# Interleaving token blocks and modulation chunks in the opening of a transformer layer, with the squares summed over channel tiles on VectorE

**Profiler page.** The page is one execution under the profiler, slowest core; times in us unless marked ns, Lnnn a source line. Parts: engine busy times, 40 slices in busy tenths (PEclk is TensorE's granted clock), DMA queues, the critical chain, the costliest instruction groups (busy, mean ns, idle before and its releaser), DMA issues. The chain is left out here.

```text
span 2397.9 us, 27356 instructions; the slowest of 8 cores (2382.4 to 2397.9 us)
## 1 busy us (share of the span) xinstructions
PE 2059.5 (86%) x11317; PEld 1719.2 (72%) x11317; DVE 1132.2 (47%) x1813; ACT 692.0 (29%) x1080; POOL 209.9 (9%) x164
## 2 busy tenths in 40 slices
PE   4899999999999999966896998634999999984686
PEld 1488888888888888835775887414888888873565
DVE  3354443444344344463102464586445554544675
ACT  3331111111111211152213112443444444333454
POOL 0000000000000000034000000043312312101000
PEclk9999999999999999988988998666999999996799
DMA  7331122223112221101113212000000000008783
GB/s 232 132 106 53 62 88 80 64 69 106 61 63 88 80 71 62 53 27 62 44 35 108 68 47 103 1 0 0 1 1 1 1 1 6 1 1 284 276 290 114
DMA packets 43258, 176.40 MB, mean 74 GB/s; under 512 B 6112, under 2 KB 9984, under 8 KB 35712
## 3 DMA queue, kind: packets, MB, share of 16 engines
q1 hardware_dynamic: 43136, 174.66, 21.7%
HBM read 169.10 MB, written 5.54 MB: 73 GB/s over the span
## 5 line engine op out<-in xcount | busy, mean ns | idle before, releaser
L165 PE MATMUL ffn_ps<-h_lo,ffn_w_hi 128*128 128x512 f32 (+1 forms) x1056 | 374.5, 355 | 3.1 <-DVE ffn_w_lo L620 3.1
L166 PE MATMUL ffn_ps<-h_hi,ffn_w_lo 128*128 128x512 f32 (+1 forms) x1056 | 374.3, 354 | 0.0
L167 PE MATMUL ffn_ps<-h_hi,ffn_w_hi 128*128 128x512 f32 (+1 forms) x1056 | 374.1, 354 | 0.0
L1565 ACT CAST sc_inverse<-sc_ps 128x512 fp32r<-128x512 f32 (+1 forms) x364 | 178.2, 567 | 154.3 <-PE sc_ps L1464 154.3
L165 PEld LDWEIGHTS ffn_ps<-h_lo,ffn_w_hi 128*128 128x128 f32 x1056 | 200.1, 189 | 31.1 <-DVE ffn_w_lo L620 3.4
L166 PEld LDWEIGHTS ffn_ps<-h_hi,ffn_w_lo 128*128 128x128 f32 x1056 | 200.2, 190 | 27.7
L167 PEld LDWEIGHTS ffn_ps<-h_hi,ffn_w_hi 128*128 128x128 f32 x1056 | 200.0, 189 | 27.8
L682 DVE SCALAR_TENSOR_TENSOR first<-ffn_ps,gate,first 128x512 f32<-128x512 f32 (+1 forms) x264 | 170.5, 660 | 92.5 <-PE ffn_ps L167 92.5
L669 DVE TENSOR_TENSOR ffn_a_whole<-ffn_a_whole,ffn_ps 128x512 f32<-128x512 f32 (+1 forms) x66 | 39.5, 599 | 355.6 <-PE ffn_ps L167 354.3
L165 PE MATMUL ffn_ps<-ffn_a_lo,ffn_w_hi 128*128 128x512 f32 (+1 forms) x528 | 187.9, 356 | 5.8 <-DVE first L682 5.8
L166 PE MATMUL ffn_ps<-ffn_a_hi,ffn_w_lo 128*128 128x512 f32 (+1 forms) x528 | 187.0, 354 | 0.0
(11 more groups left out here) (399 smaller groups left out, 4181.6 us busy)
## 6 DMA issues: line engine op xcount, KB each, us to landing
ffn_raw<-in_w_ffn_dram SPq DMA_DIRECT2D x66, 512.0 KB, 4.6
first<-in_w_gu_dram SPq DMA_DIRECT2D x17, 1024.0 KB, 5.8
ffn_ada_w<-in_w_ada_late_dram SPq DMA_DIRECT2D x32, 512.0 KB, 3.7
row<-in_w_ada_late_dram SPq DMA_DIRECT2D x32, 512.0 KB, 3.7
ada_ada_w<-in_w_ada_dram SPq DMA_DIRECT2D x6, 2048.0 KB, 14.6
projection_raw<-in_w_rw_dram SPq DMA_DIRECT2D x15, 512.0 KB, 4.5
first<-in_w_gate_dram SPq DMA_DIRECT2D x6, 1024.0 KB, 18.4
first<-in_w_down_dram SPq DMA_DIRECT2D x6, 1024.0 KB, 6.6
```

The source lines that it names most:

```text
L165: pe.matmul(out, whi, alo, start=start, stop=False)
L166: pe.matmul(out, wlo, ahi, start=False, stop=False)
L167: return pe.matmul(out, whi, ahi, start=False, stop=stop)
L1565: act.copy(*inverses(u, l)).then_inc(t_copied[u], 1)
```

**Starting point.**

- median of 3 runs: 2400.24 us
- the profiled execution, its own time: 2399.88 us
- its span on the slowest core (core 4): 2397.9 us
- spans of the 8 cores: 2382.4 to 2397.9 us
- PE, DVE, ACT busy, share of the span: 86%, 47%, 29%
- core 4, 0 to 110 us: PE, DVE, ACT busy: 71.42, 32.64, 31.15 us
- core 4, 50 to 60 us: PE busy, granted clock: 0.58 us, 0.55

**Computes.**

```python
mod_x = (jax.nn.silu(c) @ w_ada[l] + b_ada[l]).reshape(B, N_MOD, D_MODEL).transpose(1, 0, 2)[:, :, None, :]
mod_c = (jax.nn.silu(c_ctx) @ w_ada[l] + b_ada[l]).reshape(N_MOD, D_MODEL)

def rmsnorm(x, g):
    y = x * lax.rsqrt(jnp.mean(x * x, axis=-1, keepdims=True) + NORM_EPS)
    return y * g

def modulated_norm(x, g, mod, i):
    return rmsnorm(x, g) * (1 + mod[i + 1]) + mod[i]

x = x + 0.5 * mod_x[2] * swiglu(modulated_norm(x, norm_ffn1[l], mod_x, 0), ffn1_wg[l], ffn1_wu[l], ffn1_wd[l])
xc = xc + 0.5 * mod_c[2] * swiglu(modulated_norm(xc, norm_ffn1[l], mod_c, 0), ffn1_wg[l], ffn1_wu[l], ffn1_wd[l])
```

**Change tried.** The load queue takes chunk 0, token block 0, chunk 1, blocks 1 and 2, then chunks 2 to 5. The squares get four buffers in place of two. VectorE adds the eight tiles of squares of a block into one sum, and TensorE sums that over the partitions with one matmul by ones per block in place of eight. The sums and the ones lie in room that the high parts of the normed tokens take over later. The programs of TensorE, VectorE and ScalarE run chunks and blocks in turn; the transposes of a chunk's rows stand one or more chunks behind its matmuls.

```diff
--- before.py
+++ after.py
@@ -224,7 +224,8 @@
             dve.tensor_copy(k.switch[:], k.core[:, s0:s0 + NO + 1])
 
 
-def opening(nc, k, hi, lo, xn, ahead):
+def opening(nc, k, hi, lo, xn, spare, ahead):
+
 
 
     COLS = BANK
@@ -236,26 +237,39 @@
         w = ph.sb("ada_w", [P, RING, KT, COLS])
         sc = ph.sb("silu_c", [P, KT, P])
         rows = ph.sb("mod_rows", [P, 2, COLS])
-        sq = h = ph.sb("squares", [P, 2, COLS])
+        SQ = 4
+        sq = ph.sb("squares", [P, SQ, COLS])
+
+        h, total = sq[:, 0:2], spare[:, 0]
         ms, rstd = k.row[:, 0:BANK], k.row[:, BANK:2 * BANK]
-        ones = ph.sb("ones", [P, P])
+        ones = spare[:, 1, 0:P]
         ps = ph.psum(4 + NB)
         loaded = [ph.sem(f"ada_loaded{s}") for s in range(RING)]
         x_loaded = [ph.sem(f"x_loaded{b}") for b in range(NB)]
-        (zeroed, silu_ready, rows_ready, rows_copied, turned, evicted, ones_ready, sq_ready, sq_used, ms_step, inv_ready,
-         rstd_ready, xn_ready, mod_ready, h_ready, hi_ready, lo_ready) = ph.sems(
-            "zeroed silu_ready rows_ready rows_copied turned evicted ones_ready sq_ready sq_used ms_step inv_ready "
-            "rstd_ready xn_ready mod_ready h_ready hi_ready lo_ready")
+        (zeroed, silu_ready, rows_ready, rows_copied, turned, evicted, ones_ready, sq_ready, sq_added, ms_step, mean_ready,
+         inv_ready, rstd_ready, xn_ready, mod_ready, h_ready, hi_ready, lo_ready) = ph.sems(
+            "zeroed silu_ready rows_ready rows_copied turned evicted ones_ready sq_ready sq_added ms_step mean_ready "
+            "inv_ready rstd_ready xn_ready mod_ready h_ready hi_ready lo_ready")
         block = ph.block()
 
         @block.sync
         def _(sp):
-            for b, (t0, tn, v) in enumerate(BLOCKS):
+            def tokens(b):
+                t0, tn, v = BLOCKS[b]
                 sp.dma_start(k.x[:, :, t0:t0 + tn], k.d_x[:, :, t0:t0 + tn]).then_inc(x_loaded[b], 16)
-            for i in range(N):
+
+            def chunk(i):
                 if i >= RING:
                     sp.wait_ge(rows_ready, i - RING + 1)
                 sp.dma_start(w[:, i % RING], k.d_w_ada[i]).then_inc(loaded[i % RING], 16)
+
+            chunk(0)
+            tokens(0)
+            chunk(1)
+            for b in range(1, NB):
+                tokens(b)
+            for i in range(2, N):
+                chunk(i)
             ahead.load(sp)
 
         @block.gpsimd
@@ -275,20 +289,33 @@
             act.wait_ge(zeroed, 1)
             act.activation(sc[:, :, 0:2].rearrange("p t v -> p v t"),
                            k.par[:, c0:c0 + 2 * KT].rearrange("p (v t) -> p v t", v=2), ACT.Silu).then_inc(silu_ready, 1)
-            for b, (t0, tn, v) in enumerate(BLOCKS):
+
+            def squares(b):
+                t0, tn, v = BLOCKS[b]
                 act.wait_ge(x_loaded[b], 16)
                 for kt in range(KT):
                     i = b * KT + kt
-                    if i >= 2:
-                        act.wait_ge(sq_used, i - 1)
-                    act.activation(sq[:, i % 2, 0:tn], k.x[:, kt, t0:t0 + tn], ACT.Square).then_inc(sq_ready, 1)
-            for b, (t0, tn, v) in enumerate(BLOCKS):
+                    if i >= SQ:
+                        act.wait_ge(sq_added, i - SQ + 1)
+                    act.activation(sq[:, i % SQ, 0:tn], k.x[:, kt, t0:t0 + tn], ACT.Square).then_inc(sq_ready, 1)
+
+            def root(b):
+                t0, tn, v = BLOCKS[b]
                 act.wait_ge(inv_ready, b + 1)
                 if b:
                     act.wait_ge(xn_ready, b * KT)
                 act.activation(rstd[:, 0:tn], ms[:, 0:tn], ACT.Sqrt).then_inc(rstd_ready, 1)
-            for i in range(2 * D // COLS):
-                rows_out(i)
+
+            squares(0)
+            rows_out(0)
+            root(0)
+            squares(1)
+            rows_out(1)
+            squares(2)
+            root(1)
+            root(2)
+            rows_out(2)
+            rows_out(3)
             act.wait_ge(mod_ready, 2)
             for kt in range(KT):
                 normed(act, k, hi, xn, 0, kt, h[:, kt % 2], kt, hi_ready, lo_ready)
@@ -305,22 +332,36 @@
                     mm = pe.transpose(ps[:, 2 + i % 2, t * P:(t + 1) * P], rows[:, i % 2, t * P:(t + 1) * P], k.ident[:])
                 mm.then_inc(turned, 1)
 
-            pe.wait_ge(ones_ready, 1)
-            for b, (t0, tn, v) in enumerate(BLOCKS):
-                for kt in range(KT):
-                    i = b * KT + kt
-                    pe.wait_ge(sq_ready, i + 1)
-                    pe.matmul(ps[:, 4 + b, 0:tn], ones[:], sq[:, i % 2, 0:tn], start=kt == 0, stop=kt == KT - 1).then_inc(
-                        sq_used, 1)
-            pe.wait_ge(silu_ready, 1)
-            for i in range(N):
+            def chunk(i):
                 if i >= 2:
                     pe.wait_ge(rows_copied, i - 1)
                 pe.wait_ge(loaded[i % RING], 16 * (i // RING + 1))
                 for kt in range(KT):
                     mm = pe.matmul(ps[:, i % 2], sc[:, kt, :], w[:, i % RING, kt, :], start=kt == 0, stop=kt == KT - 1)
                 mm.then_inc(rows_ready, 1)
-                turn(i)
+
+            def mean_square(b):
+                t0, tn, v = BLOCKS[b]
+                pe.wait_ge(sq_added, (b + 1) * KT)
+                pe.matmul(ps[:, 4 + b, 0:tn], ones[:], total[:, t0:t0 + tn], start=True, stop=True).then_inc(ms_step, 1)
+
+            pe.wait_ge(ones_ready, 1)
+            pe.wait_ge(silu_ready, 1)
+            chunk(0)
+            mean_square(0)
+            chunk(1)
+            turn(0)
+            mean_square(1)
+            mean_square(2)
+            chunk(2)
+            turn(1)
+            chunk(3)
+            turn(2)
+            turn(3)
+            chunk(4)
+            chunk(5)
+            turn(4)
+            turn(5)
 
         @block.vector
         def _(dve):
@@ -335,18 +376,47 @@
                                   ALU.add).then_inc(evicted, 1)
 
             dve.memset(sc[:], 0.0).then_inc(zeroed, 1)
-            for b, (t0, tn, v) in enumerate(BLOCKS):
-                dve.wait_ge(sq_used, (b + 1) * KT)
+
+            def summed(b):
+                t0, tn, v = BLOCKS[b]
+                for kt in range(1, KT):
+                    i = b * KT + kt
+                    dve.wait_ge(sq_ready, i + 1)
+                    if kt == 1:
+                        ins = dve.tensor_tensor(total[:, t0:t0 + tn], sq[:, (i - 1) % SQ, 0:tn], sq[:, i % SQ, 0:tn], ALU.add)
+                        ins.then_inc(sq_added, 2)
+                    else:
+                        dve.wait_ge(sq_added, i)
+                        ins = dve.tensor_tensor(total[:, t0:t0 + tn], total[:, t0:t0 + tn], sq[:, i % SQ, 0:tn], ALU.add)
+                        ins.then_inc(sq_added, 1)
+
+            def inverse(b):
+                t0, tn, v = BLOCKS[b]
+                dve.wait_ge(ms_step, b + 1)
                 if b:
                     dve.wait_ge(rstd_ready, b)
-                dve.tensor_scalar(ms[:, 0:tn], ps[:, 4 + b, 0:tn], 1.0 / D, EPS, ALU.mult, ALU.add).then_inc(ms_step, 1)
-                dve.wait_ge(ms_step, b + 1)
+                dve.tensor_scalar(ms[:, 0:tn], ps[:, 4 + b, 0:tn], 1.0 / D, EPS, ALU.mult, ALU.add).then_inc(mean_ready, 1)
+                dve.wait_ge(mean_ready, b + 1)
                 dve.reciprocal(ms[:, 0:tn], ms[:, 0:tn]).then_inc(inv_ready, 1)
+
+            def scaled(b):
+                t0, tn, v = BLOCKS[b]
                 dve.wait_ge(rstd_ready, b + 1)
                 for kt in range(KT):
                     dve.tensor_tensor(xn[:, kt, t0:t0 + tn], k.x[:, kt, t0:t0 + tn], rstd[:, 0:tn], ALU.mult).then_inc(
                         xn_ready, 1)
-            for i in range(2 * D // COLS):
+
+            summed(0)
+            inverse(0)
+            scaled(0)
+            mods_out(0)
+            summed(1)
+            summed(2)
+            inverse(1)
+            scaled(1)
+            inverse(2)
+            scaled(2)
+            for i in range(1, 2 * D // COLS):
                 mods_out(i)
             dve.wait_ge(evicted, 2 * D // COLS)
             for v in range(2):
@@ -2193,6 +2263,8 @@
         k.lora = k.first[:, HP * L:(HP + 2) * L].rearrange("p (n l) -> p n l", l=L)
 
         with ExitStack() as front:
+            with ExitStack() as early:
+                spare = sb(early, "sums", [P, 2, NT])
             hi = sb(front, "h_hi", [P, KT, NT], F32R)
             with ExitStack() as early:
                 xn = sb(early, "x_normed", [P, KT, NT])
@@ -2200,7 +2272,7 @@
             load_constants(nc, k)
             with ExitStack() as ffn:
                 ahead = Ahead(sb(ffn, "ffn1_raw", [P, 2, KT, P]), w_ffn1, first_loaded[0])
-                opening(nc, k, hi, lo, xn, ahead)
+                opening(nc, k, hi, lo, xn, spare, ahead)
                 swiglu(nc, k, hi, lo, xn, w_ffn1, w_ada_late, ahead)
             raw = sb(front, "projection_raw", [P, 3, KT, P])
```

**Forecast.** The prediction took TensorE's queue to set the opening's end, with VectorE ordering the middle. First feed-forward matmul at about 89 us instead of 111 us, 22 us less, passed on by the feed-forward stage: 2378 us, range 2367 to 2390 us.

**Effect.** New time over old: 0.9914, so faster.

The changed kernel takes 2380.15 us in the median of five executions against 2400.24 us before. In two of the five, before and after, one die ran at a lower clock and took up to 8% longer; without these the medians are 2379.23 and 2399.73 us, the ratio is 0.9914, and its 95% interval is 0.9892 to 0.9937. The gain is about 20 us, or 0.9%. The profiled execution took 2379.23 us, its slowest core (core 3) 2377.4 us against 2397.9 us. The time of most experiments rests on one execution, and so they are judged first by where the first feed-forward matmul stands in the trace, on each of the eight cores, and only then by their times.

A forecast was written before the change was run, and what follows sets the result against it.

The forecast's parts named there:

- TensorE idles about 12 us for it: Opening before the change: chunk 0's rows are copied only at 58.80 us, behind the roots, leaving TensorE idle about 12 us.
- some 20 us of matmuls taken off TensorE: Opening, TensorE: the change removes 21 of 24 ones-matmul pairs, about 20 us.
- VectorE orders the middle: Middle of the opening: VectorE's queue sets the order; block 0 summed at 31 us, blocks 1 and 2 near 49.5 us.
- 4 us, for the mean and the reciprocal: Block 0 on VectorE, between sums and scaling: mean and reciprocal take 4 us, the reciprocal alone 3.35 us.
- The forecast of 41 us: Block 0 on VectorE: sums until 31 us, mean and reciprocal 4 us, scaling 5 us, so done at 41 us.
- chunk 2 slowed by the idle time before it: TensorE, chunk 2: stands behind the matmuls of blocks 1 and 2; TensorE idles some 6 to 9 us and is slowed.
- Chunk 2 was forecast to end near 59 us: TensorE, middle of the opening: chunk 2 ends near 59 us, chunk 3 near 67 us, its transpose at 69 us.
- chunk 5 no longer waits for chunk 4's transposes: TensorE, end of the opening: chunks 4 and 5 run back to back at 7.03 us each, until 83.5 us.
- Chunk 0 was forecast at 17.5 us: Loads: chunk 0 lands first, at about 17.5 us, and block 0 at about 24 us.
- 5.5 us "as before": After chunk 5: copy, transpose, bias, gate and first weight casts take about 5.5 us; first feed-forward matmul at about 89 us.
- it is passed on whole: Feed-forward stage: bound by TensorE, it passes on the opening's gain of 22 us.
- The strongest way to the other side: Opening: late chunks 2 and 3 and TensorE's lower clock make it end near 113 us, giving about 2403 us.

**Why the prediction was right, and which of its terms were off.**

The main cause of the outcome: the new order of the engines' queues together with the new order of the loads makes the opening shorter by some 21 us in the middle of the cores (first feed-forward matmul at 86.3 us in place of 107.6 us), and the feed-forward stage, in which TensorE is busy for 387 of 390 us, hands this on. The move of the sums to VectorE, the other half of the change, is no part of the gain: with the squares summed on TensorE again and all else as changed, the first feed-forward matmul came at 82.0 us, and the one execution that can be compared took 2372.94 us, 5.4 us less than the fastest of the changed kernel (2378.32 us).

The prediction gave 2378 us, and 2380.15 us were measured. Its account of what holds the opening up is borne out. That the number came so close is in part luck, as several terms were off by 1 to 3 us and cancel. Point by point:

- **Where the time was lost before.** The prediction said that ScalarE copies chunk 0's rows only behind all the roots, and that TensorE idles about 12 us for it. That was the fault the queues mend. ScalarE takes its program in order: chunk 0's matmuls ended at 47.5 us (40.44 + 7.03), the copy ran at 58.80 us; after the change it runs at 27.46 us. The Trainium skill, "Perfetto Trace Analysis", section "Tensor Engine Instruction (MATMUL, LD_WEIGHTS)", calls ScalarE, VectorE and GpSimd strictly first in, first out; this trace agrees, by those 11 us.
- **Neither order does it alone.** With the new order of the queues alone (sums on TensorE, four buffers of squares) the first feed-forward matmul came 8.3 us sooner than before; with the new order of the loads alone 10.1 us later, and the kernel took 2409.35 us; with both, and the sums left on TensorE, 25.6 us sooner. The two do not add up (-8.3 + 10.1 = +1.8), because what lands first must be what a queue takes first: with the tokens loaded first, the new queue of TensorE stood until 31.8 us for chunk 0 (middle of the cores), and with chunk 0 loaded first, the old queue of TensorE, which took all squares ahead of it, came to it only at 47.3 us (37.2 us before). The prediction took both into its path, but named neither as the cause.
- **The additions on VectorE.** The prediction counted some 20 us of matmuls taken off TensorE as what the change removes. It was 16.9 us (22.27 - 5.36), and the term misleads: TensorE idled 13.4 us for VectorE's sums instead. With the sums alone moved in the kernel before, the first feed-forward matmul came only 1.9 us sooner (2397.32 us at best). In the new order the additions cost 4.3 us (86.3 against 82.0 us). Those of block 0 cost nothing: its mean began at 30.4 us, and at 30.7 us with the sums on TensorE (middle of the cores). Those of blocks 1 and 2 stand behind block 0's scaling, on core 3 from 41.85 to 50.81 us, and TensorE's chunk 2 stands behind the ones-matmuls that need them. So chunk 2 began 2.0 us later than with the sums on TensorE and, behind the idle time, took 2.2 us more. The prediction did forecast that VectorE orders the middle (sums at 31, scaled at 41, all summed at 49.5 us; measured 30.0, 41.8 and 50.8), and that is why its sum came out though its wording of the gain did not. The Trainium skill, "VectorE: DVE Perf Modes", section "The TRN2 errata — SBUF-src ops pay a fixed extra latency per instruction", has 691 ns for an fp32 tensor_tensor of 512 elements; the trace agrees with 692 ns.
- **A term left out.** Between block 0's sum and its scaling the prediction had 4 us, for the mean and the reciprocal. It was 6.9 us (30.0 to 36.94 us on core 3): the ones-matmul and its way to VectorE took 2.2 us and the root 0.7 us besides. The forecast of 41 us had room for 1 us of that, and the sum was there 1 us sooner than forecast, so the scaling ended only 0.8 us late.
- **TensorE's clock.** The prediction had chunk 2 slowed by the idle time before it, and said nothing of chunk 1. On core 3 both were slowed (8.97 and 9.23 us in place of 7.03), as the granted clock was 0.71, 0.80 and 0.68 in the three stretches from 30 to 60 us; with the sums on TensorE, and so no gaps, it was 1.00 in all three. The slower chunk 1 cost nothing, as TensorE idled 6.01 us behind it; the slower chunk 2 did. A clock of 0.5 in these rows is 1.2 GHz, 1.0 is 2.4 GHz. The Trainium skill, "TensorE: Matmul & The Clock Gate", section "What's actually happening", has the lower clock as the default that activity releases; the trace agrees: the clock was 0.55 in the 10 us of the kernel before in which TensorE was busy for 0.58 us.
- **Chunks 2 and 3.** Chunk 2 was forecast to end near 59 us and ended at 61.1 us. From there to the start of chunk 4 the forecast had some 10 us, and it was 8.5 us (61.11 to 69.59 us). The two errors nearly cancel.
- **The last two chunks.** That chunk 5 no longer waits for chunk 4's transposes was forecast with the right end (83.5 us; measured 83.49 us, 69.59 + 13.90). With those transposes put back ahead of chunk 5 the first feed-forward matmul came 5.4 us later.
- **The landings.** Chunk 0 was forecast at 17.5 us and block 0 at 24 us; on core 3 they came at 15.27 and 23.28 us. The earlier chunk 0 won nothing, as TensorE idled 5.96 us behind it.
- **The end.** From chunk 5 to the first feed-forward matmul the prediction took 5.5 us "as before". It was 4.45 us in both kernels (106.70 to 111.15 us, and 83.49 to 87.94 us), and this is why the first feed-forward matmul came at 87.94 us and not at 89 us. The lead was then 23.2 us on the latest core and not 22 us. That it is passed on whole was slightly too good: 20.5 us of it were left at the end.

The strongest way to the other side, that VectorE's queue and shared loading make chunks 2 and 3 late and hold TensorE at the lower clock until the opening again ends near 113 us, did not come about: chunk 2 ended 2.1 us late, and chunks 3 to 5 ran at 7.03 us or less each. A kernel that was slowed by the new order of the loads is among the runs: with the loads alone changed, the first feed-forward matmul came at 120.40 us on the latest core. There it was TensorE's old queue that made the loading costly, and not VectorE's.

One part of the change is not separated: the four buffers of squares. With two, the ones-matmuls of blocks 1 and 2 held TensorE for 12.2 us (from about 28.2 to 40.44 us, granted clock 1.00); with four, in the new order, for 10.49 us. So an estimate of what the buffers saved TensorE is some 2 us; what they bring in the changed kernel, where VectorE empties them, is not shown.

**What to carry to other kernels.**

Where several engines work in order through a stage that is fed by loads, write each queue in the order in which its work becomes ready, and the loads in the order in which the queues want them; change both together: here the loads alone lost 10 us, and the queues alone gave 8 of the 26 us that both gave. Before work is moved off the busiest engine, look whether that engine idles in the stretch anyway: here the moved sums left gaps in which its clock fell, and its next chunk started later and ran slower; leaving the sums where they were was 4 to 5 us better. The Trainium skill, "Perfetto Trace Analysis", section "Optimization Strategy", says that interleaving regimes whose most contended engine differs may improve performance; the runs here agree with it, with 8.3 us for the queues alone and 25.6 us with the loads.

**What the runs showed of the hardware that was not expected.**

- The same ones-matmuls of all squares took 22.3 us in the kernel before, with two buffers of squares and behind idle time, and 17.5 us (7.03 + 10.49) with four buffers and a granted clock of 1.00 in the new order. A block of 512 tokens took 7.03 us, the same as a chunk's eight matmuls.
- After about 6 us without a matmul TensorE's next pair of ones-matmul records took 2.07 us, against 1.02 us right behind a chunk (with the loads in the old order).
- Cores differ by up to 5.5 us in when the first feed-forward matmul comes (105.62 to 111.15 us before). The spread is there when the first tokens land: ScalarE's first square starts at 12.5 to 12.8 us on the four early cores and at 16.8 to 17.6 us on the four late ones. Which cores end late changes from one execution to the next; so a change of a few microseconds in the opening has to be read over all cores.
- In two experiments the last stage's matmuls took 432 ns in place of 394 ns in the median on the slowest core, with nothing changed there. In one of them this core took 138.8 us from its first to its last projection matmul, a core with 394 ns 133.5 us, and their granted clocks from 2150 to 2390 us were 0.81 and 0.87.
